# A new slot order for the projection stage of a transformer trunk: lags of the gated-attention parts, their stores moved from GpSimd's queue to SyncE's

## The chip, the cores and the metric

The kernel runs on one core of one Trainium2 chip. The metric is the device time of one execution in microseconds (us), lower is better.

## What is computed

One layer of a diffusion backbone on 2048 latent tokens of width 1024 with 256 context tokens: a modulated norm, one input projection of 2848 columns, three mixers on its parts, an output projection, and an expert-choice mixture of 16 experts. The stage that matters here is the projection, and what prepares the gated linear attention (GLA) from it:

```python
h = modulate(rmsnorm(x, norm1_w[i]), m_lat[0], m_lat[1])
conf_u, q, k, v, af, ab, r, sc_u = jnp.split(h @ w_in, SPLITS, axis=-1)
decay = lambda z, w, bb: heads(jax.nn.log_sigmoid((z @ w + bb).astype(jnp.float32)) / GLA_TAU)
b = jnp.cumsum(a_c, axis=3)
g = b[:, :, :, -1]
u = jnp.einsum('bhnck,bhncv->bhnkv', k_c * jnp.exp(g[:, :, :, None] - b), v_c)
q_c = chunk(q) * jnp.exp(b)
k_rel = k_c * jnp.exp(-b)
z = a * jax.nn.sigmoid(gte)
z = depthwise_conv(z.reshape(B * rows, GRID_W, C), w, b).reshape(B, L, C)
```

## The kernel before

The program is a sequence of stages with a barrier between most of them: input norm, projection (`phase_project`), GLA scan, mixing, output projection, routing, experts. The change touches `phase_project` alone.

**Tiles, units and slots.** TensorE computes the projection in 23 tiles of 128 output columns (the first has 32), in the order of the list `tiles` (L339). Each tile has four units of 512 tokens, and tiles of kind "b" have a fifth of 256 context tokens, half as long. There are 99 units. A unit is 24 matmuls (eight steps of the contraction, each three products of a high and a low part, L53) into one of four PSUM banks. All five engines run through the same numbered slots, `for u in range(NSLOT)`, but nothing else than semaphores holds them together: an engine executes its own list in order and waits where a semaphore says so. In slot u TensorE computes unit u, and ScalarE evicts unit u-1 (`evict`, L587) to a staging tile, from which GpSimd's queue stores it to DRAM (`store`, L502).

**Weights.** SyncE's queue loads the raw weights of a tile (`weights`, L434, 512 KB) into one buffer `wraw`. ScalarE rounds them (`split`, L580), VectorE takes the rest (`split`, L683), and only then may the next load be issued (semaphore `w_lo_ready`).

**Parts.** Beside the tiles run 20 parts of the GLA preparation: four heads, and for each the context (256 tokens, called a context part here) and four stretches of 512 tokens (latent parts). Part j begins in slot 21+3j, called its slot b. Its steps in the kernel before, with their slots:

- SyncE loads af, vt, kd and qd of the part (`part_loads`, L440) in slot b-1. A load of kd waits for `k1_ready` of the part before.
- TensorE computes the decay logits zb (`logits`, L801) in b, turns the values (`turn`, L810) into btv in b+1, turns the decayed keys kp into btk at the start of b+3, and multiplies bu (`update`, L815) behind the unit of b+3.
- ScalarE computes three functions into ke (`logs`, L607) in b, then `exps` (L625) and `value_rows` (L618) in b+1, `key_rows` (L651, btk to ktok) in b+3, behind the `logs` of the next part, and `update` (L657) in b+4.
- VectorE does `decays` (L698) in b: ke, two running sums into bs (called the scans here, L707 and L708), four small copies, ke again and gsum. In b+1 it does `keys` (L724): ke, kp, kc and dm.
- GpSimd does `middle` (L510) in b and `queries` (L518) in b+1 (three products; the second rewrites bs), and in b+2 issues the seven stores of 256 KB of a latent part (`part_stores`, L534): vtok, ke, kc, dm, q1, bs, q4.
- SyncE stores the two halves of ust (`update_store`, L464) in b+5.

The tiles ke, bs, dm, q1, kc, q4, vtok, kd and qd exist once. So `logs` of the next part waits for the store of ke, `decays` for that of bs, `value_rows` for that of vtok.

**Taps.** VectorE also computes a 31-tap convolution of each of two 128-channel groups (`tap`, L744), spread evenly over the slots between two numbers: 48 to 70 for the first group, 80 to 98 for the second (L763 to L771). In a slot the taps come first, then `decays`, `keys` and `split`.

Of the kernel before, what the change touches and what calls it, by code (L numbers as in the profile page):

```python
# [330 lines left out]
def phase_project(nc, v, sem):  # L331
# [8 lines left out]
              (V_OF[2], "b"), (V_OF[3], "b"), (256, "g"), (0, "a"), (OFF_Q + P, "u")]  # L340
             + [(OFF_SC + P * i, "u") for i in range(5)] + [(384, "g"), (128, "a"), (OFF_SC + 5 * P, "u")]
# [32 lines left out]
    NSLOT = max(NU + 1, START + PERIOD * NJ + 3)  # L374
# [15 lines left out]
    with ExitStack() as st:  # L390
# [40 lines left out]
        with nc.Block() as block:  # L431
            @block.sync
            def _(sp):
# [6 lines left out]
                def part_loads(j):  # L440
# [4 lines left out]
                    if p == 0:  # L445
                        wait_stored(sp, max(tile_at[OFF_K + P * (h // 2)], tile_at[V_OF[h]]))
                    elif p == 1:
                        wait_stored(sp, tile_at[OFF_Q + P * (h // 2)])
# [9 lines left out]
                    if lat(j):  # L458
                        wait(sp, "q4x_ready", lat_before(j))
                        for d in (0, DK):  # L460
                            sp.dma_start(qd[d:d + DK, 0:w], v.uT[OFF_Q + h * DK:OFF_Q + (h + 1) * DK, o:o + w]
                                         ).then_inc(S["q_loaded"], 16)

# [21 lines left out]
                for u in range(NSLOT):  # L485
                    if u + 1 in begins:
                        part_loads(begins[u + 1])
                    if u - 2 in first and first.index(u - 2) + 2 < n_tiles:
                        weights(first.index(u - 2) + 2)
                    if u - 5 in begins:  # L490
                        update_store(begins[u - 5])
                    if u == first[g_tiles[1]]:
                        conv_store(0)
                conv_store(1)
# [6 lines left out]
            def _(pool):  # L501
# [32 lines left out]
                def part_stores(j):  # L534
                    if not lat(j):
                        return
                    h, p = parts[j]
                    l, n = slice((p - 1) * NB, p * NB), lat_before(j)
                    pool.wait_ge(S["v_read"], j + 1)
                    pool.dma_start(v.vtok[h, :, 4 * (p - 1):4 * p, :], vtok[:, :, :]).then_inc(S["v_stored"], 16)  # L540
                    pool.wait_ge(S["k3x_ready"], j + 1)
                    pool.dma_start(v.prep[4, h, :, l], ke[:, :]).then_inc(S["k3x_stored"], 16)
                    pool.wait_ge(S["kc_ready"], n + 1)
                    pool.dma_start(v.prep[2, h, :, l], kc[:, :]).then_inc(S["kc_stored"], 16)
                    pool.wait_ge(S["k1_ready"], n + 1)
# [1620 lines left out]
```

## Time and profile before

| what | value |
|---|---|
| runs of the kernel before | 2496.21, 2506.37, 2516.1 us, median 2506.37 |
| the profiled execution's own time | 2496.21 us |
| its span in the profile | 2494.5 us |
| mean granted TensorE clock | 0.935 of full speed |
| TensorE busy with matmuls | 2228.4 us, 89% of the span |
| VectorE, ScalarE, GpSimd busy | 1418.3, 948.8, 454.6 us |
| TensorE's waits in the projection (137 to 800 us) | 32.5 us for ktok, 7.3 us for the first weights |

An engine's busy time adds up its instructions; overlapping matmuls count once. Idle time before an instruction is put down to the semaphore that came last. A DMA's row shows the time its engine needs to issue it, not its transfer.

### The profile page before, as it was taken

The page shows a single profiled execution, that of the slowest core. Times are in us where ns is not written, and L with a number is a line of the kernel's source. Part 1 is how long each engine was busy: PE and PEld are TensorE (multiplying, and loading weights), DVE is VectorE, ACT ScalarE, POOL GpSimd, SP SyncE. Part 2 cuts the span into 40 slices and gives each one's busy share as a digit, 9 for nine tenths or more (in the row PEclk, how much of TensorE's full clock was granted, in tenths as well). Part 3 has the DMA queues.
Part 4 walks back from the last instruction along what each step waited for, and adds up shares of the span by engine and source line. Part 5 has one row for each costly group of instructions (what it writes and reads, how often), then busy time and mean ns, then how long its engine had stood idle before and what let it go on. Part 6 is the DMA issues. An engine that isn't in the chain of part 4 may idle for free. (4 is left out here: it accounts for less than half of the span.)

```text
span 2494.5 us, 35170 instructions
## 1 busy us (share of the span) xinstructions
PE 2228.4 (89%) x13556; PEld 1900.1 (76%) x13556; DVE 1418.3 (57%) x2265; ACT 948.8 (38%) x1531; POOL 454.6 (18%) x492
## 2 busy tenths in 40 slices
PE   7789989989994885499947999999999999999995
PEld 2358767777783771388836999999999999999994
DVE  3720435787683725666675556555555555655556
ACT  3721335333410005522202444444444444444445
POOL 1111334444500002100011011111111111111120
PEclk9989989999997787699958999999999999999997
DMA  7612465565534747233372466566565566665665
GB/s 263 227 42 68 128 175 134 155 188 166 142 94 181 316 163 304 117 127 122 115 269 98 184 237 234 189 215 208 189 228 196 202 224 236 212 208 202 202 210 220
DMA packets 185085, 460.88 MB, mean 185 GB/s; under 512 B 16100, under 2 KB 45060, under 8 KB 178340
## 3 DMA queue, kind: packets, MB, share of 16 engines
q1 hardware_dynamic: 151284, 338.69, 38.1%
q0 software_dynamic: 32560, 112.60, 15.1%
q10 hardware_dynamic: 1152, 8.39, 0.8%
q8 instruction: 56, 0.92, 0.2%
q14 instruction: 33, 0.27, 0.0%
HBM read 357.21 MB, written 102.42 MB: 184 GB/s over the span
## 5 line engine op out<-in xcount | busy, mean ns | idle before, releaser
L55 PE MATMUL bh<-xt_hi,shi 128*128 128x256 f32 x2048 | 580.5, 283 | 3.2 <-DVE slo L1966 3.2
L56 PE MATMUL bh<-xt_lo,shi 128*128 128x256 f32 x2048 | 580.3, 283 | 0.0
L57 PE MATMUL bh<-xt_hi,slo 128*128 128x256 f32 x2048 | 580.2, 283 | 0.0
L1966 DVE TENSOR_TENSOR slo<-raw,shi 128x1024 fp32r<-128x1024 f32 x384 | 456.0, 1222 | 162.3 <-ACT shi L1884 159.0
L1884 ACT ACTIVATE shi<-raw 128x1024 fp32r<-128x1024 f32 x384 | 388.8, 1050 | 127.2 <-PE eby L57 127.2
L55 PEld LDWEIGHTS bh<-xt_hi,shi 128*128 128x128 f32 x2048 | 393.9, 192 | 4.3 <-issue 3.7
L56 PEld LDWEIGHTS bh<-xt_lo,shi 128*128 128x128 f32 x2048 | 394.0, 192 | 0.6
L57 PEld LDWEIGHTS bh<-xt_hi,slo 128*128 128x128 f32 x2048 | 393.9, 192 | 0.0
L55 PE MATMUL bank<-h_hi,whi 128*128 128x512 f32 (+1 forms) x736 | 296.1, 402 | 7.3 <-DVE wlo L686 7.3
L56 PE MATMUL bank<-h_lo,whi 128*128 128x512 f32 (+1 forms) x736 | 292.0, 397 | 0.0
L57 PE MATMUL bank<-h_hi,wlo 128*128 128x512 f32 (+1 forms) x736 | 291.0, 395 | 0.0
L55 PE MATMUL eby<-shi,ht_hi 128*128 128x512 f32 x512 | 204.6, 400 | 7.0 <-DVE slo L1966 6.9
L56 PE MATMUL eby<-slo,ht_hi 128*128 128x512 f32 x512 | 201.0, 393 | 0.0
L57 PE MATMUL eby<-shi,ht_lo 128*128 128x512 f32 x512 | 201.0, 393 | 0.0
L1772 POOL TENSOR_TENSOR epause<-epause 128x1 f32<-128x1 f32 x60 | 38.5, 642 | 866.4 <-DVE gidx L1987 478.1
L1888 ACT ACTIVATE sil<-bh 128x256 f32<-128x256 f32 x128 | 49.2, 384 | 358.7 <-PE bh L57 358.6
L1971 DVE TENSOR_TENSOR hft<-sil,bh 128x256 f32<-128x256 f32 x128 | 53.9, 421 | 211.4 <-ACT sil L1888 211.4
L55 PEld LDWEIGHTS bank<-h_hi,whi 128*128 128x128 f32 (+1 forms) x736 | 139.1, 189 | 39.4 <-DVE wlo L686 7.6
L57 PEld LDWEIGHTS bank<-h_hi,wlo 128*128 128x128 f32 (+1 forms) x736 | 138.5, 188 | 33.4 <-issue 1.0
L56 PEld LDWEIGHTS bank<-h_lo,whi 128*128 128x128 f32 (+1 forms) x736 | 138.7, 189 | 31.1 <-issue 1.0
L604 ACT ACTIVATE stage<-bank 128x512 f32<-128x512 f32 (+3 forms) x83 | 47.6, 579 | 215.9 <-PE bank L57 215.7
L757 DVE SCALAR_TENSOR_TENSOR acc<-zbuf,vcol,acc 128x1568 f32<-128x1568 f32 (+14 forms) x60 | 125.0, 2083 | 1.5
(310 smaller groups left out, 3499.7 us busy)
## 6 DMA issues: line engine op xcount, KB each, us to landing
raw<-in_exp_w_dram SPq DMA_DIRECT2D x96, 2048.0 KB, 11.8
adaw<-in_ada_w_dram POOLq DMA_DIRECT2D x20, 1024.0 KB, 6.7
uT<-stage POOLq DMA_DIRECT2D x72, 256.0 KB, 2.4
wraw<-in_w_in_dram SPq DMA_DIRECT2D x22, 512.0 KB, 7.8
xb<-in_x_dram SPq DMA_DIRECT2D x16, 512.0 KB, 6.7
prep<-q POOLq DMA_DIRECT2D x32, 256.0 KB, 9.3
xt<-in_x_dram SPq DMA_DIRECT2D x16, 512.0 KB, 4.2
x2d<-xt SPq DMA_DIRECT2D x16, 512.0 KB, 2.6
```

Source lines behind the costliest of these rows:

```text
L55: nc.tensor.matmul(out, w_hi, x_hi, start=start, stop=False)
L56: nc.tensor.matmul(out, w_hi, x_lo, start=False, stop=False)
L57: return nc.tensor.matmul(out, w_lo, x_hi, start=False, stop=stop)
L604: nc.scalar.activation(stage[slot_of[u]][0:m, 0:w], src, ACT.Silu if kind == "r" else ACT.Copy).then_inc(S["act_read"], 1)
L757: nc.vector.scalar_tensor_tensor(a3[:, :, lo:hi], z3[:, :, lo + s:hi + s], wcol, a3[:, :, lo:hi], ALU.mult, ALU.add).then_inc(S["tap_added ...
L1772: pool.tensor_tensor(pause[:, 1:2], pause[:, 0:1], pause[:, 0:1], ALU.add).then_inc(S["carried"], 1)
L1884: nc.scalar.activation(item_dst(shi, n), item_src(n), ACT.Copy).then_inc(S["w_hi_ready"], 1)
L1888: nc.scalar.activation(sil[f % 2][:, :], bh[f % 2][:, 0:CAP], ACT.Silu).then_inc(S["silu_ready"], 1)
L1966: nc.vector.tensor_tensor(item_dst(slo, n), item_src(n), item_dst(shi, n), ALU.subtract).then_inc(S["w_lo_ready"], 1)
L1971: nc.vector.tensor_tensor(hft[f % 2][:, :], sil[f % 2][:, :], bh[f % 2][:, CAP:2 * CAP], ALU.mult).then_inc(S["hidden_ready"], 1)
```

## The change

It reorders the slots of `phase_project`; the arithmetic stays. The second query tile moves from place 10 to place 6 of `tiles`, and the last short-convolution tile ahead of the second gate and value tiles, so the second group's taps now run in slots 84 to 98 and the first group's in 52 to 74. Of a part, TensorE now turns the values in b (was b+1), turns the keys in b+2 and updates behind the unit of b+2 (both b+3). ScalarE does `value_rows` in b ahead of `logs`, `key_rows` in b+2, `update` in b+3. VectorE does `decays`, `keys` and `split` ahead of the taps of a slot. The seven stores are issued by SyncE, in slot b+2 behind the loads of the next part. The next weights are asked for in the first slot of a tile (was two slots later) and ahead of the loads; ust is stored in b+4 (was b+5).

```diff
-              (V_OF[2], "b"), (V_OF[3], "b"), (256, "g"), (0, "a"), (OFF_Q + P, "u")]
-             + [(OFF_SC + P * i, "u") for i in range(5)] + [(384, "g"), (128, "a"), (OFF_SC + 5 * P, "u")]
+              (OFF_Q + P, "u"), (V_OF[2], "b"), (V_OF[3], "b"), (256, "g"), (0, "a")]
+             + [(OFF_SC + P * i, "u") for i in range(6)] + [(384, "g"), (128, "a")]
...
-                        wait_stored(sp, max(tile_at[OFF_K + P * (h // 2)], tile_at[V_OF[h]]))
-                    elif p == 1:
-                        wait_stored(sp, tile_at[OFF_Q + P * (h // 2)])
+                        wait_stored(sp, max(0, tile_at[OFF_K + P * (h // 2)], tile_at[OFF_Q + P * (h // 2)], tile_at[V_OF[h]]))
...
+                def part_stores(j):
...
+                    sp.wait_ge(S["v_read"], j + 1)
+                    sp.dma_start(v.vtok[h, :, 4 * (p - 1):4 * p, :], vtok[:, :, :]).then_inc(S["v_stored"], 16)
...
+                    sp.wait_ge(S["q4x_ready"], n + 1)
+                    sp.dma_start(v.prep[3, h, :, l], bs[:, :]).then_inc(S["q4x_stored"], 16)
...
                 for u in range(NSLOT):
+                    if u in first and first.index(u) + 2 < n_tiles:
+                        weights(first.index(u) + 2)
                     if u + 1 in begins:
                         part_loads(begins[u + 1])
-                    if u - 2 in first and first.index(u - 2) + 2 < n_tiles:
-                        weights(first.index(u - 2) + 2)
-                    if u - 5 in begins:
-                        update_store(begins[u - 5])
+                    if u - 2 in begins:
+                        part_stores(begins[u - 2])
+                    if u - 4 in begins:
+                        update_store(begins[u - 4])
...
-                    if u - 2 in begins:
-                        part_stores(begins[u - 2])
...
                     if u in begins:
+                        value_rows(begins[u])
                         logs(begins[u])
                     if u - 1 in begins:
                         exps(begins[u - 1])
-                        value_rows(begins[u - 1])
+                    if u - 2 in begins:
+                        key_rows(begins[u - 2])
                     if u - 3 in begins:
-                        key_rows(begins[u - 3])
-                    if u - 4 in begins:
-                        update(begins[u - 4])
+                        update(begins[u - 3])
...
+                    if u in begins:
+                        decays(begins[u])
+                    if u - 1 in begins:
+                        keys(begins[u - 1])
+                    if u in first and first.index(u) + 1 < n_tiles:
+                        split(first.index(u) + 1)
                     for ch in range(2):
...
-                    if u in begins:
-                        decays(begins[u])
-                    if u - 1 in begins:
-                        keys(begins[u - 1])
-                    if u in first and first.index(u) + 1 < n_tiles:
-                        split(first.index(u) + 1)
...
                     if u in begins:
-                        logits(begins[u])
-                    if u - 1 in begins:
-                        j = begins[u - 1]
+                        j = begins[u]
+                        logits(j)
                         pe.wait_ge(S["v_loaded"], 16 * (j + 1))
                         wait(pe, "v_read", j)
                         turn(vt, btv, j, "v_turned")
-                    if u - 3 in begins:
-                        j = begins[u - 3]
+                    if u - 2 in begins:
+                        j = begins[u - 2]
...
                     if u < NU:
                         unit(u)
-                    if u - 3 in begins:
-                        update(begins[u - 3])
+                    if u - 2 in begins:
+                        update(begins[u - 2])
```

ScalarE around the `logs` of a context part, in the kernel before (stage is an eviction of a unit, ke three times the `logs`, ktok the `key_rows` of the part before it):

```order
L604 ACTIVATE stage<-bank 128x512 [waits b_st0,b_multiplied]
L612 ACTIVATE ke<-zb 128x256 [waits b_k3x_stored,b_k3p_ready,b_logits_ready]
L614 ACTIVATE ke<-ke 128x256 [waits b_abs_ready]
L616 ACTIVATE ke<-ke 128x256 [waits b_exp_ready]
L655 ACTIVATE ktok<-btk 128x512 [waits b_updated,b_k_turned]
```

and in the changed kernel, the same place:

```order
L655 ACTIVATE ktok<-btk 128x512 [waits b_updated,b_k_turned]
L604 ACTIVATE stage<-bank 128x512 [waits b_st0,b_multiplied]
L623 ACTIVATE vtok<-btv 128x256 [waits b_v_stored,b_updated,b_v_turned]
L612 ACTIVATE ke<-zb 128x256 [waits b_k3x_stored,b_k3p_ready,b_logits_ready]
L614 ACTIVATE ke<-ke 128x256 [waits b_abs_ready]
L616 ACTIVATE ke<-ke 128x256 [waits b_exp_ready]
L661 ACTIVATE ust<-bu 128x512 [waits b_u_stored,b_updated]
```

The copy to ktok no longer stands behind an instruction that waits for the store of ke (`k3x_stored`); the copy to vtok now stands ahead of the `logs`.

VectorE between the scans of a latent part and the next part, while the taps of the first group run, in the kernel before (acc is a tap, the four rows from ke to dm are `keys`):

```order
L722 TENSOR_TENSOR gsum<-mg 128x4
L757 SCALAR_TENSOR_TENSOR acc<-zbuf,vcol,acc 128x32x50 [waits b_tap_added]
L729 TENSOR_TENSOR ke<-ke,kd 128x512 [waits b_k_loaded,b_k3_decay]
L733 TENSOR_TENSOR kp<-ke,fac_k 128x512 [waits b_k_turned,b_fac_ready,b_k3x_ready]
L741 SCALAR_TENSOR_TENSOR kc<-dm,kd 128x512 [waits b_kc_stored,b_k1_decay]
L742 TENSOR_TENSOR dm<-dm,kd 128x512
L757 SCALAR_TENSOR_TENSOR acc<-zbuf,vcol,acc 128x32x51 [waits b_tap_added]
L757 SCALAR_TENSOR_TENSOR acc<-zbuf,vcol,acc 128x32x52 [waits b_tap_added]
L757 SCALAR_TENSOR_TENSOR acc<-zbuf,vcol,acc 128x32x53 [waits b_tap_added]
L702 SCALAR_TENSOR_TENSOR ke<-zb,ke 128x256 [waits b_log_ready]
```

and in the changed kernel:

```order
L724 TENSOR_TENSOR gsum<-mg 128x4
L759 SCALAR_TENSOR_TENSOR acc<-zbuf,vcol,acc 128x32x51 [waits b_tap_added]
L759 SCALAR_TENSOR_TENSOR acc<-zbuf,vcol,acc 128x32x52 [waits b_tap_added]
L731 TENSOR_TENSOR ke<-ke,kd 128x512 [waits b_k_loaded,b_k3_decay]
L735 TENSOR_TENSOR kp<-ke,fac_k 128x512 [waits b_k_turned,b_fac_ready,b_k3x_ready]
L743 SCALAR_TENSOR_TENSOR kc<-dm,kd 128x512 [waits b_kc_stored,b_k1_decay]
L744 TENSOR_TENSOR dm<-dm,kd 128x512
L688 TENSOR_TENSOR wlo<-wraw,whi 128x1024 [waits b_w_hi_ready]
L759 SCALAR_TENSOR_TENSOR acc<-zbuf,vcol,acc 128x32x53 [waits b_tap_added]
L759 SCALAR_TENSOR_TENSOR acc<-zbuf,vcol,acc 128x32x54 [waits b_tap_added]
L704 SCALAR_TENSOR_TENSOR ke<-zb,ke 128x512 [waits b_log_ready]
```

Between gsum and `keys` stood one tap, now there are two; behind `keys` stood three, now two. It is so in all eight parts with taps before, and in all seven now.

SyncE's queue at the third part of the first head (loads of part 3), in the kernel before:

```order
L450 DMA af<-uT 32x512 [waits b_logits_ready]
L452 DMA vt<-uT 128x512 [waits b_v_turned]
L456 DMA kd<-uT 64x512 [waits b_k1_ready,b_k3x_ready]
L456 DMA kd<-uT 64x512
L461 DMA qd<-uT 64x512 [waits b_q4x_ready]
L461 DMA qd<-uT 64x512
L469 DMA upd<-ust 64x512 [waits b_u_read]
L470 DMA upd<-ust 64x512
L437 DMA wraw<-in_w_in_dram 128x8x128 [waits b_w_lo_ready]
```

and in the changed kernel (the stores of bs and of q4 follow):

```order
L437 DMA wraw<-in_w_in_dram 128x8x128 [waits b_w_lo_ready]
L448 DMA af<-uT 32x512 [waits b_logits_ready]
L450 DMA vt<-uT 128x512 [waits b_v_turned]
L454 DMA kd<-uT 64x512 [waits b_k1_ready,b_k3x_ready]
L454 DMA kd<-uT 64x512
L459 DMA qd<-uT 64x512 [waits b_q4x_ready]
L459 DMA qd<-uT 64x512
L468 DMA vtokd<-vtok 128x512 [waits b_v_read]
L470 DMA prep<-ke 128x512 [waits b_k3x_ready]
L472 DMA prep<-kc 128x512 [waits b_kc_ready]
L474 DMA prep<-dm 128x512 [waits b_k1_ready]
L476 DMA prep<-q 128x512 [waits b_q1_ready]
```

The weights moved ahead of the loads, and the stores of a part, GpSimd's before, stand behind both. In five parts the first slot of a tile is a slot b+2, as here: slots 29, 38, 47, 59 and 71, parts 2, 5, 8, 12 and 16.

## Rows read from the trace of the kernel before

**Rows 1.** The page: the span.

```profile
span 2494.5 us, 35170 instructions
```

**Rows 2.** Busy time in a window, all parts: us, PE, PEld, DVE, ACT, POOL, PEclk, DMA share, GB/s.

```profile
275.00:685.00 410.00, 376.96 (x1695) 301.44 (x1695) 258.86 (x295) 169.89 (x362) 180.55 (x216) 0.95 0.57 158
```

**Rows 3.** TensorE's waits, 137 to 800 us: total, times, longest.

```profile
PE bu L820 <- ACT ktok L655: 32.5, 11, 6.2
```

**Rows 4.** Timeline: start, duration; scans of parts 1, 6, 11, 16; last update.

```profile
272.57 1.22 DVE L707 TENSOR_TENSOR_SCAN bs<-begin,ke 64x512 f32<-64x512 bf16 x1
...
378.53 1.22 DVE L707 TENSOR_TENSOR_SCAN bs<-begin,ke 64x512 f32<-64x512 bf16 x1
...
486.79 1.22 DVE L707 TENSOR_TENSOR_SCAN bs<-begin,ke 64x512 f32<-64x512 bf16 x1
...
598.44 1.22 DVE L707 TENSOR_TENSOR_SCAN bs<-begin,ke 64x512 f32<-64x512 bf16 x1
...
683.35 1.06 PE L820 MATMUL bu<-vtok,ktok 128*128 128x128 f32 x8
```

**Rows 5.** Timeline of VectorE in part 3, no taps.

```profile
322.13 1.22 DVE L707 TENSOR_TENSOR_SCAN bs<-begin,ke 64x512 f32<-64x512 bf16 x1 [4.43 <-DMA prep<-bs]
...
325.77 1.00 DVE L722 TENSOR_TENSOR gsum<-mg 128x4 f32<-128x4 f32 x1
...
327.78 0.69 DVE L733 TENSOR_TENSOR kp<-ke,fac_k 128x512 f32<-128x512 f32 x1 [0.41 <-DVE ke L729]
...
330.35 1.77 DVE L742 TENSOR_TENSOR dm<-dm,kd 128x512 f32<-128x512 f32 x1
...
345.25 1.22 DVE L707 TENSOR_TENSOR_SCAN bs<-begin,ke 64x512 f32<-64x512 bf16 x1 [2.05 <-DMA prep<-bs]
```

**Rows 6.** GpSimd's queue: the store of bs of part 3.

```profile
336.20 0.54 POOL L550 DMA_DIRECT2D prep<-bs  x1
```

**Rows 7.** SyncE's queue behind part 3.

```profile
332.21 1.11 SPq L456 DMA_DIRECT2D kd<-uT  x2
333.36 1.25 SPq L461 DMA_DIRECT2D qd<-uT  x2
```

**Rows 8.** Busy time in the burst of transfers between parts 3 and 4.

```profile
333.00:346.00 13.00, 7.46 (x43) 6.50 (x44) 1.45 (x2) 3.20 (x6) 4.80 (x10) 0.80 0.84 246
```

**Rows 9.** Timeline of VectorE in part 13, with taps.

```profile
536.39 1.22 DVE L707 TENSOR_TENSOR_SCAN bs<-begin,ke 64x512 f32<-64x512 bf16 x1 [4.64 <-issue]
...
540.94 2.24 DVE L757 SCALAR_TENSOR_TENSOR acc<-zbuf,vcol,acc 128x1952 f32<-128x1952 f32 x1
...
544.93 1.65 DVE L733 TENSOR_TENSOR kp<-ke,fac_k 128x512 f32<-128x512 f32 x1
...
548.55 6.62 DVE L757 SCALAR_TENSOR_TENSOR acc<-zbuf,vcol,acc 128x1920 f32<-128x1920 f32 x3
```

**Rows 10.** Timeline of TensorE: logits, turn and update, undisturbed and after a wait.

```profile
374.68 1.12 PE L807 MATMUL zb<-af,wab 33*128 33x512 f32 x2
...
501.58 1.12 PE L807 MATMUL zb<-af,wab 33*128 33x512 f32 x2
502.64 0.66 PE L812 MATMUL btk<-ident,kp 128*128 128x128 f32 x4
...
508.59 1.06 PE L820 MATMUL bu<-vtok,ktok 128*128 128x128 f32 x8
...
520.94 1.12 PE L807 MATMUL zb<-af,wab 33*128 33x512 f32 x2
...
642.32 2.07 PE L820 MATMUL bu<-vtok,ktok 128*128 128x128 f32 x8 [3.53 <-ACT ktok L655]
```

**Rows 11.** Timeline of ScalarE: the sigmoid of the first gate tile.

```profile
401.20 1.28 ACT L599 ACT_TABLE_LOAD   x1
402.49 1.92 ACT L599 ACTIVATE zbuf<-zbuf 128x2048 f32<-128x2048 f32 x1
404.43 1.28 ACT L600 ACT_TABLE_LOAD   x1
```

**Rows 12.** Timeline of VectorE at the end of the stage.

```profile
736.14 22.56 DVE L757 SCALAR_TENSOR_TENSOR acc<-zbuf,vcol,acc 128x1888 f32<-128x1888 f32 x11
```

More of the change, by code:

```diff
@@ L373, in phase_project @@
     begins = {START + PERIOD * j: j for j in range(NJ)}
-    NSLOT = max(NU + 1, START + PERIOD * NJ + 3)
+    NSLOT = max(NU + 1, START + PERIOD * NJ + 2)
     def span(j):
@@ L462, in part_loads @@
                                          ).then_inc(S["q_loaded"], 16)
+                def part_stores(j):
+                    if not lat(j):
+                        return
+                    h, p = parts[j]
+                    l, n = slice((p - 1) * NB, p * NB), lat_before(j)
+                    sp.wait_ge(S["v_read"], j + 1)
+                    sp.dma_start(v.vtok[h, :, 4 * (p - 1):4 * p, :], vtok[:, :, :]).then_inc(S["v_stored"], 16)
+                    sp.wait_ge(S["k3x_ready"], j + 1)
+                    sp.dma_start(v.prep[4, h, :, l], ke[:, :]).then_inc(S["k3x_stored"], 16)
+                    sp.wait_ge(S["kc_ready"], n + 1)
+                    sp.dma_start(v.prep[2, h, :, l], kc[:, :]).then_inc(S["kc_stored"], 16)
+                    sp.wait_ge(S["k1_ready"], n + 1)
+                    sp.dma_start(v.prep[1, h, :, l], dm[:, :]).then_inc(S["k1_stored"], 16)
+                    sp.wait_ge(S["q1_ready"], n + 1)
+                    sp.dma_start(v.prep[0, h, :, l], q1[:, :]).then_inc(S["q1_stored"], 16)
+                    sp.wait_ge(S["q4x_ready"], n + 1)
+                    sp.dma_start(v.prep[3, h, :, l], bs[:, :]).then_inc(S["q4x_stored"], 16)
+                    sp.wait_ge(S["q4p_ready"], n + 1)
+                    sp.dma_start(v.prep[5, h, :, l], q4[:, :]).then_inc(S["q4p_stored"], 16)
                 def update_store(j):
@@ L532, in queries @@
                                        ALU.mult).then_inc(S["q4p_ready"], 1)
[L534 to L545, printed above, removed]
-                    pool.dma_start(v.prep[1, h, :, l], dm[:, :]).then_inc(S["k1_stored"], 16)
-                    pool.wait_ge(S["q1_ready"], n + 1)
-                    pool.dma_start(v.prep[0, h, :, l], q1[:, :]).then_inc(S["q1_stored"], 16)
-                    pool.wait_ge(S["q4x_ready"], n + 1)
-                    pool.dma_start(v.prep[3, h, :, l], bs[:, :]).then_inc(S["q4x_stored"], 16)
-                    pool.wait_ge(S["q4p_ready"], n + 1)
-                    pool.dma_start(v.prep[5, h, :, l], q4[:, :]).then_inc(S["q4p_stored"], 16)
                 pool.memset(wab[:, :, :], 0.0).then_inc(S["cleared"], 1)
@@ L672, in _ @@
                         exps(begins[u - 1])
-                        value_rows(begins[u - 1])
+                    if u - 2 in begins:
+                        key_rows(begins[u - 2])
                     if u - 3 in begins:
-                        key_rows(begins[u - 3])
-                    if u - 4 in begins:
-                        update(begins[u - 4])
+                        update(begins[u - 3])
                     if u in first and first.index(u) + 1 < n_tiles:
                         split(first.index(u) + 1)
+                if NSLOT - 3 in begins:
+                    update(begins[NSLOT - 3])
             @block.vector
```

2 lines of the change are left out of this document (added).

## The prediction

> **What bounds the kernel now.** I read the page first: 2494.5 us of span [rows 1], most of it TensorE. The change is in the projection alone, so I looked there for what TensorE waits for: 32.5 us in 11 waits, all for the key rows ktok [rows 3]. In the 410 us in which the parts run, TensorE is idle 33 us and its clock stands at 0.95 of full speed [rows 2], about 20 us more. Both have one source. Without a wait a latent part takes 19.36 us of TensorE, from 501.58 to 520.94 (three units, logits, two turns, update) [rows 10]. But the parts come slower: from one scan of bs to the next, 345.25 - 322.13 = 23.1 us [rows 5]. VectorE is released there by the DMA that stores bs. So what bounds this stretch is a loop that TensorE is not in: scan, exponentials, keys, store of bs, next scan. TensorE meets it later, where the ktok copy stands behind the logs, which wait for the store of ke.
>
> Only the context parts, which store nothing but their update, let the stage catch up. Five parts take 378.53 - 272.57 = 106.0 us, then 108.3 and 111.6, and the last stretch to the last update (683.35, done with the unit's tail at 683.8) 85.4: 411.2 us in all [rows 4]. The sum below works this number out anew. All else in the program stays.
>
> **Loop S, the store, without taps.** From the scan to the end of dm are 330.35 + 1.77 - 322.13 = 10.0 us [rows 5]. In the kernel before a burst follows from 332.21 [rows 7] until bs lands at 345.25: 13.0 us in which 13 x 246 = 3.2 MB pass, at 0.84 of the DMA engines' time, so 293 GB/s when full [rows 8]. That is 10.9 us of full rate and 2.1 us of start and end. GpSimd issues bs at 336.20 [rows 6], 8.5 us before it lands. In the changed kernel kd, qd (0.51 MB), six stores up to bs (1.54 MB) and about one unit's store (0.26) must pass: 2.3 MB, 8.0 us at 293 GB/s, plus 2.1. The update's store has left the burst and the next af, vt come earlier. So S = 10.0 + 10.1 = 20.1 us against 23.1. Issuing ten DMAs on SyncE takes about 10 x 0.6 = 6 us [rows 7] and hides under the transfer. The bounds: 10.0 + 6 + 2.1 = 18.1, if only the issuing costs; 23.1, if the burst drains as before. I take 20.1, as the burst was near full.
>
> The Trainium skill, DMA: Bandwidth & Descriptors, section SWDGE vs HWDGE vs iDMA, and its specifications give about 1 us to the first byte for GpSimd's queue and 0.6 us for SyncE's. By that S would be 0.4 us shorter still, some 4 us over eleven stores; no row here separates it.
>
> **Loop C, through TensorE, is new.** The turn of kp now stands in b+2 instead of b+3, ahead of the unit, and the next logits stand behind that unit and the update. Chain: scan to kp 327.78 + 0.69 - 322.13 = 6.3 us [rows 5]; turn and unit 508.59 - 502.64 = 5.95, update 0.9 [rows 10]; logits to the next scan 378.53 - 374.68 = 3.85 [rows 4, 10] plus, as the turn of the values and the vtok copy now stand ahead of the logs, 1.3, so 5.2. Together 18.4 us, under TensorE's 19.36. Without taps C costs nothing, and with the clock halved after a wait still about 20.
>
> **Taps.** Now two taps stand between gsum and the keys where one stood, 2.2 us more [rows 9]. Before, kp was ready 10.2 us after the scan, dm 12.2 (544.93 + 1.65, and 548.55, less 536.39) [rows 9]; with one tap more and GpSimd's products over by then, 11.8 and 12.9. C becomes 11.8 + 5.95 + 0.9 + 5.2 = 23.9 us. TensorE reaches the turn 13.0 us after its logits and kp comes at 17.0, so it waits 4 us. After a wait of 3.53 the update took 2.07 us instead of 1.06 [rows 10]: the clock is at its lower level for a while. In the kernel before that falls behind the chain; now the turn and the unit are in it. I add 1.6: 25.5. S with taps is 23.0.
>
> **Weights ahead of loads and stores.** In parts 2, 8, 12 and 16 SyncE waits in b+2 for w_lo of a tile that is split in that very slot. TensorE is in b+2 at 7.7 us after the scan; eviction 0.6, turn and ktok 1.1, rounding 1.1, rest 1.2 give 11.7, where dm was ready at 10.0. Then 0.51 MB of weights pass ahead: 1.8 us, and an issue of 0.6. S = 20.1 + 1.7 + 1.8 + 0.6, about 24.4. In part 8 the sigmoid with two table loads, 4.5 us [rows 11], stands ahead too (its gate tile ends in slot 46): 28.4 with 0.5 hidden. With taps (12, 16) the rest of the weights comes at 16.3 instead of 11.7: 29.0. Before, this request came two slots later, behind the loads, and GpSimd's stores did not wait for it.
>
> The Trainium skill, DMA: Bandwidth & Descriptors, section Queues, rings and completion order, says that a DMA engine takes one ring's descriptors in order and goes round between rings. By that the stores shared with the weights before and stand wholly behind them now, which is the 1.8 us; shared, it would be about 0.9, and the sum 4 us less. The trace shows no store behind a weight load on one queue.
>
> **The sum,** in periods from scan to scan. A split between scan and keys (parts 1, 4, 10, 14, 18) adds 1.2.
> - Parts 1 to 6: 21.3, 24.4, 20.1, 21.3, and 16.4 behind the context part (kp at 4.5, an estimate from half-width instructions; then the rest of C with short turns, 11.9): 103.5 against 106.0.
> - 6 to 11: 20.1, 20.1, 28.4, 20.8, 17.6: 107.0 against 108.3.
> - 11 to 16: 25.5, 29.0, 25.5, 26.7, 19.4: 126.1 against 111.6.
> - 16 to the end of slot 81: 29.0, 25.5, 21.3, and 22.7 for part 19 (17.3 to its update, as the second sigmoid delays its exponentials by about 3.4, and a unit of 5.4): 98.5 against 85.4.
>
> 435.1 - 411.2 = +23.9, and 1.3 for the longer way from the first logits to a scan: +25 us. The wait for ktok goes, some 33 us, and a larger one for kp takes its place.
>
> **Edits at nothing.** The query tile is needed only at part 10, slot 51, and is stored long before in both orders; its evictions cost the same in either place. GpSimd loses 16 x 7 issues of 0.54 us [rows 6] and is idle anyway. The second taps have 15 slots of 5.44 us, 82 us, for 31 x 2.1 = 65 us (the last eleven took 2.05 each) [rows 12] and three splits; they end some 5 us before TensorE, and their 1 MB store with the last unit's. If this cover goes, it costs up to 5 us.
>
> The profiled execution's own time is 2496.2 us, 1.7 over its span and the lowest of three; its result would be 2521. Against the median, 2506.4, the same difference gives 2531. About 1% is what a measurement of this kernel can tell from no change.
>
> **Rivals.**
> - *A, the stores win (faster).* A burst thinner by 0.9 MB and no gate at the weights: S falls under 19.4 without taps, and weights cost nothing. For: the burst is at 0.84 and GpSimd's issues are gone. Against: C with taps stays. Then 94, 97, 116 and 91 for the four stretches: 398, 13 less, 2493. If the taps cost nothing either, all waits go, with the clock some 52 us: 2454. It decides faster by over 1% where the periods with taps stay under 21 us.
> - *B, no gate at the weights (same).* If w_lo is there in time and the load shares the engines: 4.3, 8.3, 3.5 and 3.5 us less than in the sum: +5, so 2511. For it: tiles are split quickly once the last one's units are done. Against: the split stands behind the first unit's eviction in the same slot.
> - *C, the loops are longer than I think (slower).* The burst drains as before (S = 23.1, +3 in eleven periods, 33 us): 2564.
> - *D, the ktok wait goes and nothing else comes:* part of A; the 11 waits are ends of loop S, so this needs S to shorten too.
>
> **How the numbers follow.** My forecast (a gain in plain parts, a loss with taps and weights) gets 0.5, A 0.17 (its strong form, where the taps cost nothing either, 0.13 of it), B 0.13, C 0.2. The range, 2486 to 2566, takes in both bounds of S and most of A, leaving out its strong form. The forecast's own range is 2511 to 2550, half of it on either side of 1%. Slower by over 1% gets half of 0.5 and all of C: 0.45; within 1% the other half, B and the weak form of A: 0.42; faster the strong form of A: 0.13.
>
> **What would show it right or wrong.** Right: TensorE waits for kp at the turn, most in parts 11 to 17 at 3 to 6 us, no longer for ktok; scan periods near 20 without taps, 25 with, 28 and more in parts 12 and 16; SyncE waits for wlo ahead of its loads in parts 2, 8, 12, 16. Wrong: periods with taps under 23 us, or bs landing later than 11 us behind dm in a plain part.

## The result and the profile after

The changed kernel takes 2569.9 us (median of four runs, 2569.56 to 2573.16), the kernel before, on the same chip, 2504.18 us (median of four, 2496.21 to 2516.1). The ratio is 1.0262, with a 95% interval of [1.0219, 1.0304]: slower by 2.6%, some 66 us. The forecast was 2531 with a range of 2486 to 2566. The direction was forecast, the size was not.

The profiled execution took 2572.1 us. Its page, beside [rows 1]:

```profile
span 2569.9 us, 35162 instructions
```

The difference of 75 us in the spans lies nearly all where the parts run. The same scans as in [rows 4], from VectorE's timeline of the changed kernel:

```profile
277.95 1.22 DVE L709 TENSOR_TENSOR_SCAN bs<-begin,ke 64x512 f32<-64x512 bf16 x1
...
393.61 1.22 DVE L709 TENSOR_TENSOR_SCAN bs<-begin,ke 64x512 f32<-64x512 bf16 x1
...
512.77 1.22 DVE L709 TENSOR_TENSOR_SCAN bs<-begin,ke 64x512 f32<-64x512 bf16 x1
...
649.08 1.22 DVE L709 TENSOR_TENSOR_SCAN bs<-begin,ke 64x512 f32<-64x512 bf16 x1
```

| stretch | before | forecast | after |
|---|---|---|---|
| part 1 to part 6 | 106.0 | 103.5 | 115.7 |
| 6 to 11 | 108.3 | 107.0 | 119.2 |
| 11 to 16 | 111.6 | 126.1 | 136.3 |
| 16 to the end of slot 81 | 85.4 | 98.5 | 102.3 |
| sum | 411.2 | 435.1 | 473.4 |

(The end of slot 81 is at 751.3 us, one unit behind the last update at 744.99.) These 62 us account for the result. Another 5 us of the spans' difference lie ahead of the first scan shown, 3.6 of them before the projection begins, and the remaining 8 in later stages. The change touches neither; the profiled execution of the kernel before was its fastest.

Over the window of [rows 2] TensorE does less, its clock is lower, and the DMA engines move less a second. The columns are those of [rows 2]:

```profile
275.00:685.00 410.00, 335.88 (x1463) 266.83 (x1462) 216.90 (x254) 147.31 (x312) 107.26 (x93) 0.91 0.51 138
```

It is idle 74 us of 410 where it was idle 33. What it waits for, 137 to 900 us, beside [rows 3]:

```profile
PE btk L814 <- DVE kp L735: 78.0, 14, 10.9
...
PE zb L809 <- DMA af<-uT: 7.5, 4, 5.6
...
PE bu L822 <- ACT ktok L655: 0.7, 1, 0.7
```

The wait for ktok is gone (32.5 to 0.7 us), and one for kp at the turn stands in its place, 2.4 times as long. But kp is late because its part begins late, so the cause stands further up. SyncE's queue shows where. Its waits from 275 to 760 us:

```profile
SPq L437 <- DVE wlo L688: 217.2, 15, 22.0
...
SPq L419 <- DVE dm L744: 69.0, 8, 14.8
```

and in the kernel before, 275 to 700 us:

```profile
SPq L419 <- DVE dm L742: 162.3, 15, 15.5
...
SPq L437 <- DVE wlo L686: 12.7, 3, 8.4
```

Before, SyncE stood waiting for a part's dm, ahead of that part's kd. Now it stands waiting for w_lo, ahead of everything that comes behind a weight load in its list. A wait of SyncE is no loss by itself; it becomes one where a DMA that could go is queued behind it.

**A plain part.** VectorE in part 3, the rows of [rows 5] in the changed kernel:

```profile
329.35 1.22 DVE L709 TENSOR_TENSOR_SCAN bs<-begin,ke 64x512 f32<-64x512 bf16 x1 [2.25 <-DMA prep<-bs]
...
334.99 0.69 DVE L735 TENSOR_TENSOR kp<-ke,fac_k 128x512 f32<-128x512 f32 x1 [0.41 <-DVE ke L731]
...
337.54 1.76 DVE L744 TENSOR_TENSOR dm<-dm,kd 128x512 f32<-128x512 f32 x1
...
352.26 1.22 DVE L709 TENSOR_TENSOR_SCAN bs<-begin,ke 64x512 f32<-64x512 bf16 x1 [2.12 <-DMA prep<-bs]
```

No weight wait stands here, and the period is still 352.26 - 329.35 = 22.9 us. Scan to the end of dm is 10.0, as the forecast had it. The burst, the group of transfers behind it, takes 352.26 - 339.30 = 13.0 us, and the forecast gave it 10.1. SyncE issues it without a gap, first the loads of kd, and bs as the sixth store:

```profile
339.37 1.11 SPq L454 DMA_DIRECT2D kd<-uT  x2
...
345.18 0.65 SPq L478 DMA_DIRECT2D prep<-bs  x1
```

and the window of ten microseconds over it (columns of [rows 2]) has the DMA engines full and still slower than in [rows 8]: 253 GB/s at a share of 1.00, against 246 at 0.84, which is 293 when full.

```profile
341.00:351.00 10.00, 10.00 (x48) 7.80 (x47) 0.69 (x1) 4.38 (x7) 0.56 (x1) 0.99 1.00 253
```

The window over the whole burst says how the 13.0 us come about:

```profile
339.30:352.26 12.96, 12.96 (x57) 10.17 (x56) 0.69 (x2) 4.38 (x7) 1.97 (x3) 0.92 0.86 222
```

12.96 us at 222 GB/s are 2.9 MB, not the 2.3 of the forecast. What it left out is the store of q4, issued 0.7 us behind that of bs, and a second store of a unit: both share the engines before bs lands. The engines are busy for 0.86 x 12.96 = 11.1 us, at 258 GB/s, and 1.8 us are start and end. Of the 3 us above the forecast some 1.9 come from the bytes and 1.3 from the rate.

**A part with weights and taps.** VectorE at parts 11 and 12 of the changed kernel, where the first slot of a tile is slot 55:

```profile
525.90 0.68 DVE L744 TENSOR_TENSOR dm<-dm,kd 128x512 f32<-128x512 f32 x1
526.50 1.21 DVE L688 TENSOR_TENSOR wlo<-wraw,whi 128x1024 fp32r<-128x1024 f32 x1
...
543.45 1.22 DVE L709 TENSOR_TENSOR_SCAN bs<-begin,ke 64x512 f32<-64x512 bf16 x1 [2.98 <-DMA prep<-bs]
...
548.00 5.05 DVE L759 SCALAR_TENSOR_TENSOR acc<-zbuf,vcol,acc 128x1760 f32<-128x1760 f32 x2
...
554.75 1.42 DVE L735 TENSOR_TENSOR kp<-ke,fac_k 128x512 f32<-128x512 f32 x1
```

SyncE's queue in the same place:

```profile
527.74 0.39 SPq L437 DMA_DIRECT2D wraw<-in_w_in_dram  x1
...
529.44 0.59 SPq L448 DMA_DIRECT2D af<-uT  x1
530.07 0.42 SPq L450 DMA_DIRECT2D vt<-uT  x1
530.59 1.11 SPq L454 DMA_DIRECT2D kd<-uT  x2
...
536.54 0.98 SPq L478 DMA_DIRECT2D prep<-bs  x1
```

and TensorE at the turn of part 12:

```profile
556.22 1.12 PE L814 MATMUL btk<-ident,kp 128*128 128x128 f32 x4 [9.59 <-DVE kp L735]
```

Read it backwards. TensorE waits 9.6 us for kp (556.17). Between that part's scan and kp lie 12.7 us, 5.05 of them in the two taps. The scan waited for bs of part 11. Its store was issued at 536.54, fourteenth behind a weight load that left at 527.74, and that one had waited for w_lo, ready at 527.71. Part 11 to part 12 takes 30.7 us; TensorE needs 19.36.

### The profile page after: what moved, and what is told of

The parts are those of the page before. It is cut to its first block and busy times, and to the rows that moved or that the text cites. A ratio compares the mean times of both kernels' runs of the same rounds, so it can differ in the third digit from the quotient of the medians.

```text
span 2569.9 us, 35162 instructions
## 1 busy us (share of the span) xinstructions
PE 2251.1 (88%) x13556; PEld 1916.0 (75%) x13556; DVE 1416.2 (55%) x2265; ACT 951.7 (37%) x1531; POOL 400.0 (16%) x380
## 5 line engine op out<-in xcount | busy, mean ns | idle before, releaser
L55 PE MATMUL bank<-h_hi,whi 128*128 128x512 f32 (+1 forms) x736 | 301.3, 409 | 7.3 <-DVE wlo L688 7.3
L56 PEld LDWEIGHTS bank<-h_lo,whi 128*128 128x128 f32 (+1 forms) x736 | 141.8, 193 | 32.5 <-issue 1.0
L604 ACT ACTIVATE stage<-bank 128x512 f32<-128x512 f32 (+3 forms) x83 | 47.9, 577 | 280.4 <-PE bank L57 280.3
L759 DVE SCALAR_TENSOR_TENSOR acc<-zbuf,vcol,acc 128x1568 f32<-128x1568 f32 (+14 forms) x60 | 130.5, 2175 | 1.5
```

The lines of the kernel that those rows point to most:

```text
L55: nc.tensor.matmul(out, w_hi, x_hi, start=start, stop=False)
L56: nc.tensor.matmul(out, w_hi, x_lo, start=False, stop=False)
L604: nc.scalar.activation(stage[slot_of[u]][0:m, 0:w], src, ACT.Silu if kind == "r" else ACT.Copy).then_inc(S["act_read"], 1)
L759: nc.vector.scalar_tensor_tensor(a3[:, :, lo:hi], z3[:, :, lo + s:hi + s], wcol, a3[:, :, lo:hi], ALU.mult, ALU.add).then_inc(S["tap_added ...
```

## The experiments

Every kernel below computes the whole of the reference; only order and queues differ. Each time is a median with its ratio to the kernel before, run on the same chip. The "stage" is the projection, from its first unit to its last store of a unit: 633.4 us before, 696.9 after. The changed kernel is at 1.0262.

### One edit taken back

The same question four times: which edit carries the 66 us? A cost that adds up with the others comes back whole. The changed kernel was not run again beside these four, and the interval of its ratio is 10 us to either side, so a gain of 12 us here is known only roughly.

**The weights** go back behind the loads, two slots later:

```diff
-                    if u in first and first.index(u) + 2 < n_tiles:
-                        weights(first.index(u) + 2)
                     if u + 1 in begins:
                         part_loads(begins[u + 1])
+                    if u - 2 in first and first.index(u - 2) + 2 < n_tiles:
+                        weights(first.index(u - 2) + 2)
```

> The changed kernel, with only the weights' requests put back: two slots later, and behind the part's loads. Theory Q (SyncE's one queue is the cause: it waits for the split of the tile, 217 us in 15 waits, and loads and stores stand behind): the 27 to 32 us periods fall to 23 to 25, the stage gets 25 to 35 us shorter, about 2540. Theory L (TensorE is now in the loop, because the keys are turned in b+2): at most 8 us shorter, TensorE still waits some 70 us for kp. Theory H (stores on SyncE's queue are slower): at most 8 us.

Measured: 2557.55 us, 1.0201 [1.0184, 1.0218]. The wait that the edit made is gone, and only 12 us come back. SyncE's and TensorE's waits:

```profile
SPq L437 <- DVE wlo L688: 13.9, 2, 11.6
...
PE btk L814 <- DVE kp L735: 73.3, 15, 8.8
```

**The stores** go back to GpSimd: `part_stores` moved back word for word, with `pool` for `sp`.

> The changed kernel, with only the seven stores of a part put back to GpSimd's queue. Theory H: the burst from kd to the landing of bs shortens, plain periods from 22.9 to about 20, tap periods too; the stage 30 us shorter. Theory Q expects a gain as well, since the stores no longer stand behind the wait for the weights: 20 to 30 us, but all of it in parts with weights ahead; plain periods stay within 1 us. Theory L: under 8 us.

Measured: 2579.24 us, 1.0292 [1.0266, 1.0318]; 9 us more than the changed kernel, where two of the three theories expected a gain of 20 us and more. SyncE waits for w_lo as before (235.8 us in 14), and TensorE for kp 45.5 and for af 40.5 us.

**The taps** go back ahead of `decays` and `keys`; **the lags** go back (values turned in b+1, keys turned and update in b+3, and ScalarE's order and the store of ust with them):

```diff
-                    if u - 2 in begins:
-                        j = begins[u - 2]
+                    if u - 3 in begins:
+                        j = begins[u - 3]
...
-                    if u - 2 in begins:
-                        update(begins[u - 2])
+                    if u - 3 in begins:
+                        update(begins[u - 3])
```

> The changed kernel, with the taps ahead of decays, keys and split again in VectorE's slots. Theory P (the second tap between gsum and keys): 7 parts of 2.2 us plus a share of the clock, 15 to 20 us shorter, all in parts 11 to 17. Theory Q: under 8 us, as kd and the stores wait for the weights and not for the keys in those parts; but the split then comes behind the taps, which could even cost a few us.

> The changed kernel, with TensorE's and ScalarE's slots of the turns, rows and update, and the update's store, as in the kernel before. Theory L: the wait for kp goes and that for ktok comes back at some 33 us, the stage 30 us shorter. Theory Q: the periods stay as long as they are (they are set by the landing of bs), TensorE waits for ktok instead of kp by nearly as much; under 10 us, as the context parts catch up better (9 to 13 us behind them instead of 16 to 20: at most 4 x 5 us = 20 us).

Measured: taps 2557.29 us, 1.0199 [1.0182, 1.0216]; lags 2562.77 us, 1.0228 [1.0209, 1.0247]. Without the lags the wait for kp shrinks to 3.7 us, but TensorE now waits for the logits' input instead:

```profile
PE zb L809 <- DMA af<-uT: 56.4, 10, 9.9
...
PE bu L822 <- ACT ktok L655: 17.5, 7, 6.0
```

What follows: taken back singly the four edits give 12, -9, 13 and 7 us, 23 of 66. Taken instead as differences to the kernel before beside each (2507.93 us here, 2504.18 at the result) they are 16, -6, 16 and 11, 38 of 66. Either way most of the loss stays: with one edit gone another wait takes its place, as the one for af does when the lags go. This design cannot size an edit here. It takes the edits one at a time on the kernel before.

### One edit alone on the kernel before

> The kernel before, with only the weights' requests moved ahead of the loads and two slots earlier. Theory Q (the wait for the split in SyncE's queue delays af, vt, kd, qd): TensorE waits for af, the stage 15 to 35 us longer, 2525 to 2540, though the stores are on GpSimd's queue. Theory S (it hurts only because the stores stand behind it): under 6 us longer.

> The kernel before, with only the earlier turns, rows and updates of TensorE, ScalarE and the update's store. Theory L' (the loop through TensorE costs only with two taps between gsum and the keys, and behind context parts): periods within 1 us of before in plain parts, 16 instead of 9 to 13 behind context parts, the stage 5 to 20 us longer. Theory R (the ktok copy ahead of the logs removes a real wait): 5 to 30 us shorter.

> The kernel before, with only the seven stores moved to SyncE's queue. The first four runs showed the stores to gain 7 us where the weights stand ahead. Theory H (SyncE's stores drain slower, at some 260 GB/s against 293): periods 0 to 2 us longer, the stage 0 to 15 us longer. My prediction's term (bs lands 3 us sooner): periods 20 to 21, the stage 20 to 35 us shorter.

> The kernel before, with only decays, keys and split put ahead of the taps of a slot. In the old tile order the first group's taps begin in slot 48, a slot b, so two or one taps stand between gsum and keys. Theory P: the store loop of the parts with taps is longer by 2 us where there are two, the stage 5 to 15 us longer. Theory N (the taps only swap places in a gap): within 3 us.

> The kernel before, with only the new order of the tiles (and the wait for the query tile with the others'). Singly measured, weights, lags and stores cost 44, 19 and 17 us and the taps nothing, 80 in sum, against 62 to 66 for the change. Theory T1 (the tiles gain some 15 us): 15 us shorter. Theory T2 (the parts' costs overlap, as SyncE's wait hides what the others add): within 5 us.

| edit alone | us | ratio | stage, us |
|---|---|---|---|
| weights first | 2553.48 | 1.0185 [1.0165, 1.0204] | 677.8 |
| lags | 2528.18 | 1.0079 [1.0061, 1.0097] | 654.6 |
| stores on SyncE | 2526.88 | 1.0075 [1.0057, 1.0093] | 654.3 |
| taps last | 2509.88 | 1.0001 [0.9987, 1.0016] | 640.7 |
| tiles | 2510.93 | 1.0005 [0.9995, 1.0016] | 637.1 |

The kernel before took 2509.48 us beside the first four and 2509.79 beside the last. The stages are those of one profiled execution each, and that of the kernel before was its fastest, that of the taps the second slowest of ten: the 7 us more of its stage are no cost that the times bear out. So the weights cost 44 us, the lags 19, the stores 17, taps and tiles nothing: 81 with the tiles' 1, of which 66 are left where they stand together. The forecast had put the weights' cost wholly on the stores behind them. Here none of the seven stores stands on SyncE's queue, and the cost is there all the same. SyncE's and TensorE's waits with the weights alone:

```profile
SPq L437 <- DVE wlo L690: 263.8, 15, 29.4
...
PE zb L811 <- DMA af<-uT: 72.2, 8, 11.7
```

and one of the eight, SyncE's queue and TensorE:

```profile
524.84 0.39 SPq L437 DMA_DIRECT2D wraw<-in_w_in_dram  x1
525.27 0.71 SPq L450 DMA_DIRECT2D af<-uT  x1
...
537.17 2.07 PE L811 MATMUL zb<-af,wab 33*128 33x512 f32 x2 [10.73 <-DMA af<-uT]
```

The 64 KB of af are asked for 0.4 us behind the 512 KB of weights, and TensorE starts 11.9 us after that request. SyncE had waited 19.5 us for w_lo before it. The queues from 524 to 538 us (packets, MB, time), and the two loads (count, size, us from issue to landing):

```profile
q0 software_dynamic: 681, 2.20, 61.2%
q1 hardware_dynamic: 1574, 1.36, 38.1%
...
wraw<-in_w_in_dram SPq DMA_DIRECT2D x1, 512.0 KB, 11.7
...
af<-uT SPq DMA_DIRECT2D x1, 64.0 KB, 11.9
```

q0 is GpSimd's queue, q1 SyncE's. GpSimd's seven stores of the part were issued from 523.04 to 526.23 us, and the DMA engines are full. So the stores matter after all, though in another queue: the wait holds the loads back until they fall into the burst of the stores, and then weights and af land together 12 us later. How much of the 44 us is the wait, the 512 KB ahead, or the burst, these runs do not say.

The lags alone bring the wait for kp (47.9 us in 14), as the forecast's loop C has it. The stores alone leave the wait for ktok and lengthen it, from 32.5 us to 49.8 in 13.

**Why do the stores cost on the other queue?** The queues' packets, MB and time from 275 to 680 us, before:

```profile
q0 software_dynamic: 11424, 37.36, 31.9%
q1 hardware_dynamic: 25372, 25.92, 24.2%
```

and with the stores alone moved:

```profile
q1 hardware_dynamic: 39656, 51.98, 52.1%
q0 software_dynamic: 3024, 9.83, 6.6%
```

The percentages are of the 16 engines' 405 us. 26.06 MB more on q1 take 27.9% of 405, 113 us: 231 GB/s. 27.53 MB less on q0 free 25.3%, 102.5 us: 269 GB/s. Both are estimates, as they count the other transfers' time as unchanged. The packets differ too: 3.27 KB each on q0, and 1.82 KB for each that q1 gained. That the smaller packets are the reason is an inference; size and rate changed together. It agrees with the burst of the changed kernel, full at 253 GB/s. So do the bursts behind part 3, before and with the stores alone moved (columns of [rows 2]):

```profile
332.21:345.25 13.04, 7.50 (x44) 6.14 (x43) 0.69 (x2) 3.21 (x6) 5.59 (x10) 0.83 0.83 242
...
334.80:348.98 14.18, 7.24 (x43) 6.28 (x43) 0.69 (x1) 3.05 (x6) 1.89 (x3) 0.83 0.85 221
```

Each moves 3.1 to 3.2 MB, in 10.8 us of the engines' time before and in 12.1 with the stores on SyncE's queue, and the period grew by 1.1 us. The median time from the issue of bs to landing is 8.0 us here, against 9.9 on GpSimd's queue, so this view alone would not show the loss: on SyncE the issue itself stands behind the loads, in part 3 at 7.0 us behind the end of dm for 4.1 before. This later issue goes with the lower rate in the same run and was not tried apart; against it as the cause stands that the engines were idle for 2.1 us of the burst, and for 2.2 before.

The Trainium skill, DMA: Bandwidth & Descriptors, section Issuing engine by pattern, calls SyncE's and ScalarE's path "generally faster" than GpSimd's. For these stores of 128 rows of 2 KB this case disagrees: about 231 against 269 GB/s, and a kernel 17 us slower.

### Which store the loop waits for

If loop S really sets the pace before, what counts is when bs lands, not how much is stored. `early_stores` is the kernel before, with two stores issued by GpSimd inside `queries`, one slot earlier, and taken out of `part_stores`:

```diff
                     pool.tensor_tensor(q1[:, :], q1[:, :], qd[:, :], ALU.mult).then_inc(S["q1_ready"], 1)
+                    pool.wait_ge(S["k3x_ready"], j + 1)
+                    pool.dma_start(v.prep[4, h, :, l], ke[:, :]).then_inc(S["k3x_stored"], 16)
                     pool.wait_ge(S["q4_decay"], n + 1)
                     pool.tensor_tensor(bs[:, :], bs[:, :], qd[:, :], ALU.mult).then_inc(S["q4x_ready"], 1)
                     pool.wait_ge(S["q4x_ready"], n + 1)
+                    pool.dma_start(v.prep[3, h, :, l], bs[:, :]).then_inc(S["q4x_stored"], 16)
```

> The kernel before, with two of GpSimd's seven stores issued earlier: ke behind the first product of queries, bs directly behind the product that makes it, in slot b+1; the other five as before. Theory M (in every variant the part's period is set by the landing of the stores of bs and ke): bs lands some 8 us sooner, periods fall to 19 to 20.5, TensorE's waits go, the stage 30 to 50 us shorter, 2460 to 2480. Rival D (the DMA engines' total traffic sets the period): bs shares the engines with the same bytes, under 10 us shorter.

Measured: 2453.04 us, 0.9772 [0.9756, 0.9788], 57 us faster than the kernel before. The same bytes go over the same queue, but the two stores that gate the next part no longer stand behind five others. From 312 us, GpSimd:

```profile
315.57 0.57 POOL L530 DMA_DIRECT2D prep<-ke  x1
316.16 1.30 POOL L532 TENSOR_TENSOR bs<-bs,qd 128x512 f32<-128x512 f32 x1
317.76 0.57 POOL L534 DMA_DIRECT2D prep<-bs  x1 [0.30 <-POOL bs L532]
```

and its DMA issues, 275 to 640 us (count, size, median us from issue to landing; 9.9 for bs before):

```profile
prep<-bs POOLq DMA_DIRECT2D x16, 256.0 KB, 2.9
```

TensorE's waits for its parts come to 1.0 us, and the window over them (columns of [rows 2]) has it busy 353.89 of 355.00 us at a clock of 1.00. The stage takes 581.0 us.

```profile
275.00:630.00 355.00, 353.89 (x1678) 284.78 (x1677) 269.72 (x295) 170.32 (x360) 169.54 (x217) 1.00 0.64 187
```

`early_stores_ktok` further moves `key_rows` ahead of `logs` on ScalarE, to see whether the ktok wait has a part that the stores don't carry.

> As early_stores, and ScalarE copies ktok ahead of the logs of the next part in slot b+3 instead of behind them. Theory M: the wait for ktok has gone already, within 5 us of early_stores. Rival R (what TensorE waits for is the order on ScalarE): 10 us or more shorter than early_stores.

Measured: 2452.65 us, 0.9774 [0.9758, 0.979], the same. The order on ScalarE costs nothing once the stores land early. The stores of ke, which the `logs` ahead of ktok wait for, and of bs were moved together; what each is worth alone was not measured.

**Is it the wait or the transfer of the weights?** `weights_early_behind` asks in the first slot too, but behind the part's loads, on the kernel before:

```diff
-                    if u - 2 in first and first.index(u - 2) + 2 < n_tiles:
-                        weights(first.index(u - 2) + 2)
+                    if u in first and first.index(u) + 2 < n_tiles:
+                        weights(first.index(u) + 2)
```

> The kernel before, with the weights asked for two slots earlier, but still behind the part's loads. Theory Q1 (the cost is that SyncE waits in the very slot of the split): the wait stays ahead of the next update's store and loads, the stage 10 to 30 us longer. Theory Q2 (the cost is the place ahead of the loads): under 5 us.

Measured: 2525.16 us, 1.0069 [1.0052, 1.0086], 15 us slower. SyncE still waits 191.0 us for w_lo, and TensorE 34.6 us for af and 16.6 for ktok. Of the 44 us some 29 are gone when one slot's loads are ahead. A request that waits early still keeps back the loads of the slots that follow, so wait, transfer and burst are not separated fully.

### The edits on a kernel without waits

On `early_stores` TensorE waits for nothing, so whatever an edit makes late shows in the time.

> early_stores with the lags of the changed kernel. Theory M (the lags cost only because the loop through the store leaves no slack, and the turn of kp now waits for it): within 6 us of early_stores, some 2455. Theory L (the loop through TensorE costs by itself where taps stand between): 8 to 20 us longer than early_stores.

> early_stores with the weights asked for early and ahead of the loads. SyncE's wait for the split is independent of the stores on GpSimd's queue: theory Q expects TensorE to wait for af as in only_weights, 15 to 45 us longer than early_stores. Theory M2 (it hurt only as the delayed loads met a late part): under 8 us longer.

> The changed kernel with the stores back on GpSimd's queue, ke and bs early as in early_stores. Theory M (the stores' landing is the main cause): 2490 or under, faster than the kernel before. Theory Q (the weights in SyncE's queue are): 2510 to 2550, TensorE waits for af and kp.

> The changed kernel with weights and lags both as before; left of the change are the stores on SyncE's queue, the taps' place and the tiles. If these keep their single costs (17, 0, 0): 2527. If the second tap between gsum and keys adds its 2.2 us in the parts with taps once the weights are out of the way: 2535 to 2545.

Measured, with the kernel before at 2506.4 us:

| kernel | us | ratio | what TensorE waits for |
|---|---|---|---|
| early stores, lags | 2489.34 | 0.9931 [0.9913, 0.9949] | kp 24.5 |
| early stores, weights first | 2538.32 | 1.013 [1.0113, 1.0147] | af 63.8 |
| changed, stores early on GpSimd | 2560.73 | 1.0208 [1.0188, 1.0229] | af 50.2, kp 25.2 |
| changed, weights and lags back | 2538.44 | 1.0131 [1.0113, 1.0149] | ktok 47.2, kp 8.1 |

`early_stores` was run beside a kernel before of 2509.79 us. Taken as differences to the kernel before beside each run, the lags cost 40 us with early stores and the weights 89 (36 and 85 if the medians themselves are subtracted). That is about twice what they cost on the kernel before, where they lay partly beside the wait for the stores, and more than any of the expectations gave them. Early stores in the changed kernel give 9 to 11 us only, which missed both theories: TensorE's wait for af, behind the weights, is 50.2 us there. With weights and lags back, what is left of the change (stores on SyncE's queue, taps, tiles) costs 32 us against 17, 0 and 1 singly. That fits the expectation with a second tap in the loop, but what of it is the taps beside the stores was not tried apart.

## Why the prediction was wrong, step by step

- **What bounds the kernel before: right.** Loop S sets it, through the stores of bs and ke. `early_stores` shows it for the two together: both land sooner, and TensorE's waits fall to 1.0 us. The price set on all waits and the clock in the strong form of rival A, 52 us, is near the 57 measured.
- **Loop S at 20.1 us: the size of the burst failed, and in the sum it weighs most.** Its front was right (10.0 us). The burst took 13.0 us, not 10.1, so S was 22.9 us. Two terms of it were too small. The forecast let 2.3 MB pass; 2.9 did, as the transfers issued just behind bs share the engines with it. And it carried 293 GB/s, from a burst shared between two queues, over to one on SyncE's, where it was 258. That the upper bound, 23.1 ("if the burst drains as before"), was so near is in part luck: fewer bytes than before passed, at a lower rate. The periods that S sets (parts 1 to 4, 6, 8, 12, 16 and 18) ran 1.5 to 4.3 us over, and only that of part 9 came as forecast. With 2.9 us of part 7's this is an estimated 28 of the 38 us by which the sum was short. Part 6 is not explained whole: its burst took 14.3 us with the engines busy for only 0.75 of it.
- **Weights ahead of loads and stores: two slots and one wait were left out.** The place was right and the periods with weights were over by little more than S's own 2.9 us (27.2 for 24.4 in part 2, 30.3 for 28.4 in 8, 32.1 and 32.2 for 29.0 in 12 and 16). Its terms, 20.1 + 1.7 + 1.8 + 0.6, add up to 24.2, not 24.4. Two things were missed. A first slot of a tile in b+1 counts too, as the loads of b+2 stand behind it: part 7 took 27.9 us for 20.1, part 11 30.7 for 25.5, 13 us together, of which 10 are left beside the longer burst. And af, which TensorE needs at the head of the next part, was never put behind the weights in the sum, only the stores were. In the changed kernel that wait is short (7.5 us), as TensorE already waits for kp; with the lags taken back it is 56.4. `only_weights` shows 44 us with no part's store on SyncE's queue, where rival B's difference had priced the gate at 20.
- **Loop C: right in its place, not in its size.** The wait for kp took the place of that for ktok, at the turn, and `only_lags` and `undo_lags` switch it on and off. It came to 78.0 us: 48 in parts 11 to 17, at 5 to 11 us each where the forecast had 3 to 6, and 30 in parts without taps, where it had none, as kp gathers what S and the weights make late. Periods with taps and no weights were 27.4, 26.5 and 27.2 us for 25.5, 26.7 and 25.5.
- **Context parts: right within about 2 us.** 18.5, 16.1 and 19.6 us behind them, forecast 16.4, 17.6 and 19.4. The last part was put 4 us too long (18.7 for 22.7), which hides part of the miss in the last stretch.
- **The tiles at nothing: right** (1 us alone, which is within the noise). **The taps** were priced in loop C only, and alone they cost nothing. In the changed kernel taking them back gives 13 to 16 us, and the wait for kp falls from 78.0 to 62.9, as loop C, new with the lags, runs through them.
- **The stores' 0.4 us shorter start** by the Trainium skill's latency figures (DMA: Bandwidth & Descriptors, Specifications): no run separates it. The burst as a whole was 2.9 us longer than the forecast's 10.1, which did not count it.
- **The rivals.** C (the burst drains as before: 2564) named the missed term and its size; what it lacked was the weights' b+1 slots. A needed S under 19.4 us, and D a shorter one as well, and it was 22.9. B, no gate at the weights, is what the runs refute most plainly.

Forecast and result differ by 39 us; the table's sums by 38. By stretch these are 12, 12, 10 and 4 us.

## What to carry to other kernels

Where one buffer serves every part, find the store that frees it and issue it the moment its data are ready, ahead of the others: here two stores moved were worth 57 us. A queue's engine executes in order, so before moving a request forward ask what it waits for and list all that stands behind it for the next two or three slots, loads included. When you price a burst, count what is issued just behind the transfer that you wait for as well, since it shares the engines. And where several loops have nearly the same length, taking back one edit says little; put each alone on a version from which the waits are gone.

## What the runs showed of the hardware

By the two queue views, the same 256 KB stores moved at about 269 GB/s in packets of 3.27 KB on GpSimd's queue and at about 231 GB/s in packets of 1.82 KB on SyncE's. That the queue issued by the hardware path is the slower one was not expected.

The Trainium skill, DMA: Bandwidth & Descriptors, section Anatomy of one DMA, SWDGE (gpsimd) path, says that a wait on a semaphore happens on the issuing engine and not in the DMA engines. The trace agrees: with the weights alone SyncE issues nothing from 505.3 to 524.84 us while it waits 19.5 us for w_lo, and GpSimd's stores are issued and moved meanwhile.

TensorE's mean granted clock was higher where it waited less: 0.91 of full speed with 74 us idle in 410 (changed), 0.95 with 33 (before), 1.00 with 1 in 355 (`early_stores`). By [rows 2] the kernel before lost 33 us idle and, at 0.95 of 410 us, about 20 more to the clock, and `early_stores` gave back 57 in all. So in this kernel a microsecond of waiting cost about another half in clock.
